# Sample caches copied as 2 KB rows, with no copies at the changes of mixer A's jobs

### What is the reference?

```python
def layer_prompt(x, ...):                       # 4 sequences of 8192 rows, width 1024
    a_qkv, (bq, bk, bv), gates = project_inputs(x, norm_gain, w_in, qk_norm_a, qk_norm_b)
    for g in range(A_GROUPS):                   # (window, dilation) = (128,1), (512,4), (2048,16)
        q, k, v = a_qkv[g]
        o, lse = dilated_prompt(q, k, v, A_WINDOWS[g], A_DILATIONS[g])
        ...
        new_a.append(jnp.stack([k[:, s_len - keep:], v[:, s_len - keep:]], axis=2))
    o_b, _ = banded_attention(bq, bk, bv, alibi_slopes(B_HEADS, 1), b_sinks, B_WINDOW, 1)
    ...
    y = merge_branches(x, jnp.stack(o_list), jnp.stack(lse_list), o_b, gates, w_branch_a, w_branch_b, w_out)

def decode_attention(q, cache_kv, k_new, v_new, n_keys, dil, slopes, sinks, window):   # 128 samples, 1 new row each
    kk = jnp.concatenate([cache_kv[:, :, 0].astype(k_new.dtype), k_new], axis=1)
    vv = jnp.concatenate([cache_kv[:, :, 1].astype(v_new.dtype), v_new], axis=1)
    ...
    keep = min(window, buf_len + t_new)
    new_kv = jnp.stack([kk[:, -keep:], vv[:, -keep:]], axis=2)     # the cache moved up by one row: the copies
    return o, lse.reshape(n, t_new, n_heads), new_kv
```

### What does the change do?

The pieces of a copy are described as 2 x 256 rows of 2 KB (half a cache row each) in place of 16 long pieces. In jobs 1 to 3 of mixer A, the first 18 units of the job that have a `copyw` lose it, and so do the last 6 units of the kernel; the others issue the copies a little closer together.

```diff
--- before.py
+++ after.py
@@ -407,9 +407,8 @@
             r = 1
             while r < L:
                 nr = min(256, L - r)
-                o = 16 if nr % 16 == 0 else (15 if nr % 15 == 0 else 1)
-                RCOPY.append((ca_d[g][n, r:r + nr, :].rearrange("(o i) c -> o (i c)", o=o),
-                              sa_d[g][n, r - 1:r - 1 + nr, :].rearrange("(o i) c -> o (i c)", o=o)))
+                RCOPY.append((ca_d[g][n, r:r + nr, :].rearrange("r (h c) -> h r c", h=2),
+                              sa_d[g][n, r - 1:r - 1 + nr, :].rearrange("r (h c) -> h r c", h=2)))
                 r += nr
     RCOPY.append((cb_d[:, 1:128, :].rearrange("n r c -> n (r c)"), sb_d[:, 0:127, :].rearrange("n r c -> n (r c)")))
 
@@ -614,6 +613,7 @@
         s3 = base % 2 if c == 0 else (s3 + 1) % 2
         sl = lambda n, base=base: (base + n) % 4
         z = sl(0)
+        job_at = len(M)
         M.append(load_halo(K3S[s3], K3S[s3].ap, (scr_kh[2][c], keptk[2][c])))
         M.append(load_halo(V3S[s3], V3S[s3].ap, (scr_vh[2][c], keptv[2][c])))
         M.append(load_halo(K2S[z], K2S[z].ap, (scr_kh[1][c], keptk[1][c])))
@@ -723,6 +723,11 @@
                             side.append(parts[i + 2][1])
                 else:
                     M.append(xload(nxt))
+        if c:
+            for u in [v for v in M[job_at:] if v.copyw][:18]:
+                u.copyw = 0
+        for u in [v for v in M if v.copyw][-6:]:
+            u.copyw = 0
     last_a = len(A) - 1
     k = "b"
     base = ring[0]
```

### Where does the old version spend its time?

One profiled execution on the slowest core, in us unless ns is written; L12 is line 12 of the kernel. 1 busy time (PEld: TensorE's weight loads), 2 busy tenths in 40 slices (PEclk: granted clock), 3 DMA queues, 4 the chain that ended last, 5 costly groups with the idle time before them and its releaser, 6 DMA issues.

```text
span 2243.2 us, 44235 instructions; the slowest of 8 cores (2224.5 to 2243.2 us)
## 1 busy us (share of the span) xinstructions
PE 1866.2 (83%) x14352; PEld 1059.9 (47%) x14352; DVE 1232.4 (55%) x1948; ACT 1187.6 (53%) x2190; POOL 432.6 (19%) x513
## 2 busy tenths in 40 slices
PE   3677676888899968988869898884887899999996
PEld 1454453554555536555445554442443445444443
DVE  3544355545455534555525556673774677667763
ACT  3544365667476745767637685785887111111110
POOL 1132102113112221121311212331223011111111
PEclk8798887999899988999979998897998999999998
DMA  7597766789857895659866688797455577666765
GB/s 177 146 219 202 143 160 136 150 171 184 183 163 154 177 200 140 172 144 207 160 151 172 167 173 188 155 167 161 141 169 135 162 212 226 203 211 200 198 181 150
DMA packets 133134, 387.66 MB, mean 173 GB/s; under 512 B 15392, under 2 KB 87600, under 8 KB 128656
## 3 DMA queue, kind: packets, MB, share of 16 engines
q10 hardware_dynamic: 5680, 178.06, 32.8%
q1 hardware_dynamic: 97024, 119.95, 19.8%
q0 software_dynamic: 30208, 86.82, 17.7%
HBM read 360.08 MB, written 230.06 MB: 263 GB/s over the span
## 4 chain that ended last, share of the span: by engine, by line
PE 60%; ACT 11%; issue 9%; DVE 8%; DMA 8%; ACTq 1%; another core or an unknown queue 1%; POOL 0%; DVEq 0%; SPq 0%; POOLq 0%
PE ps L1141 19%; PE ps L1252 9%; PE ps L1138 8%; PE ps L1199 6%; PE ps L1179 5%; PE ps L1271 5%; PE ps L1284 4%; PE ps L1152 2%; DMA rw<-win 2%; DMA sa<-ra 2%; ACT nl L1385 2%; DVE pt L1575 2%; DMA xT<-scr_x 2%; ACT expt L1404 2%; ACT sq L1357 1%
## 5 line engine op out<-in xcount | busy, mean ns | idle before, releaser
L1141 PE MATMUL ps<-xT,rw 128*128 128x512 bf16 x2368 | 629.3, 401 | 52.5 <-DMA xT<-scr_x 34.4
L1575 DVE TENSOR_TENSOR pt<-expt,mask 128x512 bf16<-128x512 f32 x512 | 379.1, 756 | 228.8 <-ACT expt L1404 207.7
L1141 PEld LDWEIGHTS ps<-xT,rw 128*128 128x128 bf16 x2368 | 235.7, 104 | 291.4 <-issue 100.0
L1404 ACT ACTIVATE expt<-ps 128x512 f32<-128x512 f32 x512 | 298.8, 602 | 94.2 <-PE ps L1179 87.0
L1357 ACT ACTIVATE sq<-ps 128x512 bf16<-128x512 f32 x257 | 151.4, 589 | 222.1 <-PE ps L1141 221.2
L1385 ACT ACTIVATE nl<-ps,epsS 128x512 f32<-128x512 f32 x257 | 175.8, 684 | 150.0 <-PE ps L1152 143.0
L1138 PE MATMUL ps<-rw,xT 128*128 128x128 bf16 x3328 | 224.0, 226 | 12.4 <-issue 11.0
L1138 PEld LDWEIGHTS ps<-rw,xT 128*128 128x128 bf16 x3328 | 212.7, 121 | 20.7 <-issue 14.5
L1199 PE MATMUL ps<-pt,rd 128*128 128x128 bf16 (+1 forms) x1280 | 186.7, 277 | 12.4 <-DVE pt L1575 6.5
L1792 POOL COPY ra<-sq 128x512 bf16<-128x512 bf16 x64 | 67.1, 1048 | 650.2 <-DVE sq L1535 575.7
L1179 PE MATMUL ps<-ra,rd 64*128 64x128 bf16 (+1 forms) x1280 | 157.1, 237 | 38.5 <-DVE ra L1614 25.8
(11 more groups left out here) (172 smaller groups left out, 2500.2 us busy)
## 6 DMA issues: line engine op xcount, KB each, us to landing
xT<-scr_x SPq DMA_DIRECT2D x40, 1024.0 KB, 10.5
sa<-ca ACTq DMA_DIRECT2D x32, 1020.0 KB, 8.9
ra<-ca POOLq DMA_DIRECT2D x48, 512.0 KB, 6.4
rw<-win POOLq DMA_DIRECT2D x72, 256.0 KB, 13.9
rb<-x SPq DMA_DIRECT2D x32, 512.0 KB, 6.1
rb<-xh SPq DMA_DIRECT2D x16, 512.0 KB, 7.5
scr_x<-xT POOLq DMA_DIRECT2D x8, 1024.0 KB, 9.3
scr_ab<-ra SPq DMA_DIRECT2D x64, 128.0 KB, 5.3
```

The source lines that it names most:

```text
L1141: ins = pe.matmul(bank[:, 0:u.ncols], lhsT=wt[:, n, :], rhs=rhs, start=(n == 0), stop=(n == 7))
L1404: act.activation(out=EXPT[u.t % 3][:, :], in_=PS[3 + u.st][:, :], func=AF.Exp, scale=0.125).then_inc(s_exp, 1)
L1575: dve.tensor_tensor(out=PT[u.t % 4][:, :].rearrange("p (a c) -> p a c", c=256), in0=EXPT[u.t % 3][:, :].rearrange("p (a c) -> p a c", c=25 ...
```

### What were the times without the change?

| what | value |
| --- | --- |
| time, median of 3 runs | 2269.33 us |
| the profiled execution: its time, span of its slowest core | 2244.81 us, 2243.2 us |
| TensorE busy (share of the span) | 1866.2 us (83%) |
| VectorE, ScalarE, GpSimd busy | 1232.4, 1187.6, 432.6 us |
| bytes moved, packets | 387.66 MB, 133134 |
| 810 to 830 us: TensorE busy, granted clock, DMA share | 2.49 us, 0.56, 1.00 |
| 1120 to 1140 us: the same | 6.88 us, 0.57, 0.86 |
| 1515 to 1550 us: the same | 10.46 us, 0.70, 0.93 |
| ScalarE's issue of a copy (L1431, 176 of them), min, median, max | 516, 517, 645 ns |
| SyncE's issue of a group 3 key halo load (L1872, 4 of them), min, median, max | 1599, 6073, 8895 ns |

### Did it help?

Slower: a run takes 91.3% more time than it did.

The changed kernel took 4342.47 us, the median of 3 runs (4324.84 to 4357.92), against 2269.33 us before: a ratio of 1.913, with a 95% interval of 1.898 to 1.928. The profiled execution's span was 4323.3 us, against 2243.2 us before. All eight cores were alike, 4305.9 to 4323.3 us.

The account below looks back on a forecast made before the run. The prediction took TensorE, busy 83% of the profiled span, to bound the kernel. From 2269 us it took 30 us for shorter DMA waits and regained clock, and added 5 us for copies and packets: 2244 us, range 2205 to 2295.

Parts of the forecast that it names:

- 2 KB pieces should cost about the same engine time: DMA engines, copies: by bytes, 2 KB pieces cost about the engine time of the old pieces.
- piece of 31 KB: Copies before the change: a piece of 31 KB holds a DMA engine about 2.07 us.
- The way to the other side: ScalarE's queue: 512-packet copies may hold it; 177 copies at 0.5 us, about 90 us, so 2330 us; slower by over 1%: 0.22.
- the 25 us that it took from SyncE: SyncE's queue: issues with hundreds of packets were held up to 25 us when it was full.
- Relief at the changes of mixer A's job: Three TensorE waits for the x load: moving about 20 copies away wins back 20 to 25 of 34.4 us.
- The wait behind the store of new cache rows: TensorE's wait on L1614, 25.8 us: the change wins back about 5 us.
- Small transfers let through between 2 KB pieces: DMA queues: 2 KB pieces let small transfers pass between them; no separate size given.
- Denser copies and 87,000 packets: Rest of the kernel: denser copies and some 87,000 packets in place of 5680 cost about 5 us.

### Why was the prediction wrong?

The prediction was 2244 us, in a range of 2205 to 2295 us, and the kernel took 4342.47 us. The main cause of the measured outcome is the number of DMA engines that a copy runs on. The change describes a copy as 2 x 256 rows of 2 KB, with 2 as the outermost size, and such a copy runs on two DMA engines in place of 16. The copies then end too slowly, their issues are held in ScalarE's queue, and TensorE waits for ScalarE, 1863.3 us in place of 126.2 us. With the same 2 KB pieces and 16 outermost the kernel took 2272.66 us, a ratio of 1.0084 to before (1.0067 to 1.0101); with the old long pieces and 2 outermost in the copies of 256 rows it took 3559.34 us. The trace has it too: packets of 4 bytes, left over when the data are counted off, were 16 a copy before and 2 a copy after, and after the change two data packets were under way at once for 73% of the copies' stretch. This agrees with the Trainium skill, "DMA: Bandwidth & Descriptors", section "Why a DMA increments its semaphore by 16 and not by 1", by which the size of the slowest dimension, other than 1, sets how many engines take part.

Point by point:

- "By bytes, 2 KB pieces should cost about the same engine time." Spread over 16 engines they did: with 16 outermost the copies' packets took 0.347 x 16 x 2271.0 = 12608 us of engine time, 7% more than the 11773 us before, and in the changed kernel 7401 us. The failed step is the one that the sentence passes over: it took for granted that the engine time is shared by 16 engines. On two it is 3701 us one after another, more than the whole kernel took before. The diff had the new order, "h r c" with h = 2, in plain sight, and the prediction used the number of rows in it but not the order. (The "piece of 31 KB" for 2.07 us is a mean that counts 2832 packets of 4 bytes; the pieces of the large copies were 64 KB, 4.36 us each in the packed trace. The sum does not hang on it.)
- The way to the other side was named: ScalarE's issue of a copy may be held as SyncE's were, and ScalarE feeds every norm and softmax. That mechanism is the one by which the time was lost, but the term was mis-sized. It stood at 0.5 us of TensorE's time a copy, about 90 us, and the span grew by 2080.1 us, 11.8 us for each of the 177 copies; the issue was held 15.4 us in the median. Behind issues ScalarE stood 2368.7 us in all, before 0.6 us. The reason given for it was off as well: the number of packets does not do it. With 512 packets a copy spread over 16 engines the median issue was 0.606 us. And the 25 us that it took from SyncE were four issues in a row, the longest single one 9.453 us.
- Relief at the changes of mixer A's job, 20 to 25 us of 34.4 us in three waits of TensorE for the load of x out of scratch. With no copies at the job changes and the old description the waits fell from 34.4 to 0.4 us on core 3, more than forecast, but the time was the same, 0.9994 of before (0.9971 to 1.0017). The step that failed is the one from a wait to the time. The wait behind the store of new cache rows grew from 25.8 to 41.7 us, though 5 us of it had been counted as a gain, and one weight load's wait from 10.1 to 17.4 us. The copies taken from three places went to others; that they lengthened these waits is likely, but not shown. The prize was also read from one core: the x load's waits were 18.4 us in the mean of the eight cores.
- Small transfers let through between 2 KB pieces. The changed kernel is no test of it, since its copies loaded two engines only. Two others are, both without copies at the job changes: with the old long pieces the kernel took 2252.07 us, and with 2 KB pieces on 16 engines (in all but the 16 smallest copies) 2272.66 us. TensorE's waits for DMAs and for the line behind the store of new cache rows, in the mean of the eight cores of one execution each, were 60.3 us with the long pieces and 27.9 us with the 2 KB ones. So that step held, though the x load itself landed no sooner (median over a core's 40 loads 12.0 to 17.3 us with long pieces, 13.9 to 21.7 us with 2 KB ones). It was paid for at ScalarE: its longest issue on the slowest core went from 0.852 to 11.4 us, its time behind issues from 1.1 to 62.9 us, and TensorE's waits for it from 134.1 to 173.9 us. Denser copies and 87,000 packets had been priced at 5 us together; the description alone cost 20.6 us net.

### What carries over to other kernels?

Read the outermost size of every DMA description before its piece size: in all kernels here it decided how many engines shared the transfer, except where a copy was one contiguous run of memory. For these copies from DRAM to DRAM it was free to choose, here "(m r) (h c) -> (r h) m c" with 16 in front for the same 2 KB pieces. The share of 16 engines in a profile's page hides a pile-up on two of them; total packets less those with data, over the number of DMAs, shows it. And a wait that is to be won should be read on all cores, with the waits that may grow in its place. A DMA issued by an engine that also computes should never be able to fill its queue: its price then is not the bandwidth but each stop of that engine, here 15.4 us in the median.

### What did the runs show of the hardware that was not expected?

The issuing engine is stopped while the DMA engines at large stand idle, and how much fits before that can be counted. The first issues of copies in the changed kernel (start us, us):

```profile
218.57 1.13 ACTq L1436 DMA_DIRECT2D sa<-ca  x1
223.48 11.68 ACTq L1436 DMA_DIRECT2D sa<-ca  x1
238.39 19.85 ACTq L1436 DMA_DIRECT2D sa<-ca  x1
261.36 17.28 ACTq L1436 DMA_DIRECT2D sa<-ca  x1
```

Each of these copies puts 256 pieces on each of two engines. The packed trace has the end of every piece. When the second issue was released, at 235.16 us, 316 of 1024 pieces were done and 708 were left, 354 an engine; at the release of the third (258.24 us) 826 of 1536, with 355 an engine left; of the fourth (278.64 us) 1336 of 2048, with 356 left. Over the 162 issues that were held for more than 2.5 us the median was 349 an engine, 698 in all. It is not a fixed number for each engine: with the same pieces and 4 outermost, the median of 104 such issues was 190 an engine, 760 in all. What sets the limit stays open.

The two ways of loading two engines hurt by different doors. Short pieces (256 an engine and copy, the changed kernel) stopped ScalarE at its issues, 15.4 us in the median, and TensorE's waits for DMAs came to 5.8 us. Long pieces of 64 KB (the kernel of 3559.34 us) never did (issues of 0.617 us in the median), and the damage went to the others' transfers: 559.5 us of waits for the x load, 110.2 us the longest.

An engine moved the copies faster when few were at work, whatever the pieces. A 64 KB piece took 4355 ns in the kernel before, on 16 engines, and 2490 ns with two outermost; a 2 KB piece 145 ns on 16 engines and 84.5 ns on two (means from the packed traces). That is 15.0 and 26.3 GB/s an engine for the long pieces, and 14.1 and 24.2 GB/s for the short ones.
